# Five of eleven down units of each feed-forward block as seven block products instead of eight

### Which function is being tuned?

```python
def swiglu(h, w_gate, w_up, w_down):      # w_gate, w_up: 1024 x 2816, w_down: 2816 x 1024
    return (silu(h @ w_gate) * (h @ w_up)) @ w_down

for l in range(2):
    x = x + 0.5 * swiglu(rms_norm(x, norm_w[l, 0]), ffn_w_gate[l, 0], ffn_w_up[l, 0], ffn_w_down[l, 0])
    x = x + mixer_l(rms_norm(x, norm_w[l, 1]))
    x = x + 0.5 * swiglu(rms_norm(x, norm_w[l, 2]), ffn_w_gate[l, 1], ffn_w_up[l, 1], ffn_w_down[l, 1])
```

### What does the change do?

Down units 2, 3, 5, 6 and 8 of each feed-forward block are computed as a 2x2 by 2x2 block product in the Winograd form of Strassen's method: seven products (21 matmuls) in place of eight (24). It needs four sums of the left blocks (128 columns each) and four of the weight blocks (512 columns each). DVE makes both, ACT makes their high parts (`S_HI`, `T_HI`) and DVE their low parts. One weight sum is written over `raw`'s last block, so the unit's own split comes after the sums. Three of the products that the method adds go to banks 1 to 3, another to bank 0, and they are summed there over the five units; `seven_added` then puts these banks into `X`. The scale of each token's norm is now put on the up side before the product (`scale_up`), so that all that goes into `X` has the factor 0.5. The splits of the first two of these units (24 and 25) no longer run during the last gate and up pair, as their sums come first; some semaphores are merged.

```diff
+SEVEN = (2, 3, 5, 6, 8)
+N7 = len(SEVEN)
...
+        f_row, f_diag = at(R0, SEQ), at(R0 + SEQ, NT, P)
+        S_AT = [R0 + o for o in (512, 1536, 2560, 6144, 7168)]
+        S_SUM = [at(o + 512, 512) for o in S_AT]
+        S_HI, S_LO = [at_r(o, 512) for o in S_AT], [at_r(o + 512, 512) for o in S_AT]
+        T_AT = [XT0 + 3072, XT0 + 1536]
+        T_SUM, T_HI, T_LO = [at(o, 1536) for o in T_AT], [at_r(o, 1536) for o in (R0 + 4096, XT0)], [at_r(o, 1536) for o in T_AT]
+        V1, V2, V34 = at(XT0 + 1536, 512), at(XT0, 512), at(XT0 + 512, 2, 512)
...
+            def sums_hi(f, k):
+                act.wait_ge(S("summed"), 2 * N7 * f + k + 1)
+                A(S_HI[k], S_SUM[k], ACT.Copy).then_inc(S("sums_hi"), 1)
...
                 for c in range(PAIRS_F):
-                    hi(base + 2 * c + 4)
+                    if c < PAIRS_F - 1:
+                        hi(base + 2 * c + 4)
                     silu_gate(f, c)
-                    hi(base + 2 * c + 5)
+                    if c < PAIRS_F - 1:
+                        hi(base + 2 * c + 5)
                     prod_hi(f, c)
-                for j in range(26, 35):
-                    hi(base + j)
+                    if c in SEVEN:
+                        sums_hi(f, SEVEN.index(c))
+                for i in range(2, 13):
+                    if i in SEVEN:
+                        k = SEVEN.index(i)
+                        act.wait_ge(S("summed"), 2 * N7 * f + N7 + k + 1)
+                        hi(base + 22 + i)
+                        A(T_HI[k % 2], T_SUM[k % 2], ACT.Copy).then_inc(S("sums_hi"), 1)
+                    else:
+                        hi(base + 22 + i)
+                    if i == 11:
+                        act.wait_ge(S("seven_sums"), 4 * f + 1)
+                        A(V1, B[0][:], ACT.Copy).then_inc(S("p1_out"), 1)
                 if f < 3:
                     next_x(s + 1)
...
+                   bc(f_row.unsqueeze(1), [P, 2, SEQ]), ALU.mult).then_inc(S("gate_scaled"), 1)
+            def scale_up(f, c):
+                dve.wait_ge(S("silu_done"), PAIRS_F * f + c + 1)
+                g = gate[:, c % 2, :].rearrange("p (b n) -> p b n", n=SEQ)
+                link(TT(g, g, bc(f_row.unsqueeze(1), [P, 2, SEQ]), ALU.mult))
             def product(f, c):
                 n = PAIRS_F * f + c
                 dve.wait_ge(S("unit_done"), u_ffn[f] + 2 * c + 2)
-                dve.wait_ge(S("silu_done"), n + 1)
...
+            def left_sums(c, k):
+                a = prod[:, c % 2, :].rearrange("p (b n) -> p b n", n=P)
+                d = S_SUM[k].rearrange("p (b n) -> p b n", n=P)
+                link(TT(d[:, 0:2, :], bc(a[:, 3:4, :], [P, 2, P]), a[:, 1:3, :], ALU.subtract))
+                link(TT(d[:, 2, :], a[:, 2, :], d[:, 0, :], ALU.subtract))
+                TT(d[:, 3, :], a[:, 0, :], d[:, 2, :], ALU.subtract).then_inc(S("summed"), 1)
+            def left_lo(f, k):
+                dve.wait_ge(S("sums_hi"), 2 * N7 * f + k + 1)
+                TT(S_LO[k], S_SUM[k], S_HI[k].bitcast(f32), ALU.subtract
+                   ).then_inc(S("sums_lo"), 1)
+            def right_sums(f, k):
+                j = u_ffn[f] + 22 + SEVEN[k]
+                dve.wait_ge(S(f"raw_loaded{j % SLOTS}"), 16 * arrivals[j])
+                dve.wait_ge(S("unit_done"), u_ffn[f] + (22 if k < 2 else 23 + SEVEN[k - 2]))
+                b = raw[:, j % SLOTS, :].rearrange("p (b n) -> p b n", n=512)
+                t3 = T_SUM[k % 2].rearrange("p (b n) -> p b n", n=512)
+                link(TT(t3[:, 0:2, :], b[:, 1:3, :], bc(b[:, 3:4, :], [P, 2, 512]), ALU.add))
+                link(TT(t3[:, 2, :], t3[:, 1, :], b[:, 1, :], ALU.add))
+                TT(b[:, 3, :], t3[:, 2, :], b[:, 0, :], ALU.add).then_inc(S("summed"), 1)
+            def right_lo(f, k):
+                dve.wait_ge(S("sums_hi"), 2 * N7 * f + N7 + k + 1)
+                TT(T_LO[k % 2], T_SUM[k % 2], T_HI[k % 2].bitcast(f32), ALU.subtract).then_inc(S("sums_lo"), 1)
+            def seven_added(f):
+                c0, c1 = slice(0, 512), slice(512, 1024)
+                dve.wait_ge(S("p1_out"), f + 1)
+                STT(X[:, 0, c0], V1, 0.5, X[:, 0, c0], ALU.mult, ALU.add)
+                dve.wait_ge(S("seven_sums"), 4 * f + 2)
+                link(TT(V2, B[1][:], V1, ALU.subtract))
+                dve.wait_ge(S("seven_sums"), 4 * f + 4)
+                links[0] += 1
+                STT(X[:, 1, c1], B[3][:], 0.5, X[:, 1, c1], ALU.mult, ALU.add).then_inc(S("dve_chain"), 1)
+                link(TT(V34, banks[:, 2:4, :], bc(V2.unsqueeze(1), [P, 2, 512]), ALU.add))
+                STT(X[:, 1, c0], V34[:, 0, :], -0.5, X[:, 1, c0], ALU.mult, ALU.add)
+                STT(X[:, 1, c1], V34[:, 0, :], 0.5, X[:, 1, c1], ALU.mult, ALU.add)
+                links[0] += 1
+                STT(X[:, 0, c1], V34[:, 1, :], 0.5, X[:, 0, c1], ALU.mult, ALU.add).then_inc(S("dve_chain"), 1)
+                dve.wait_ge(S("dve_chain"), links[0])
...
                 for c in range(PAIRS_F):
                     scale_gate(f, c)
-                    lo(base + 2 * c + 4)
+                    if c < PAIRS_F - 1:
+                        lo(base + 2 * c + 4)
+                    scale_up(f, c)
                     product(f, c)
-                    lo(base + 2 * c + 5)
+                    if c < PAIRS_F - 1:
+                        lo(base + 2 * c + 5)
                     prod_lo(f, c)
-                for j in range(26, 35):
-                    lo(base + j)
-                factor = [half_rstd[:, t:t + 1] for t in range(NT)]
+                    if c - 1 in SEVEN:
+                        left_lo(f, SEVEN.index(c - 1))
+                    if c in SEVEN:
+                        left_sums(c, SEVEN.index(c))
+                for i in range(2, 11):
+                    if i in SEVEN:
+                        right_sums(f, SEVEN.index(i))
+                        lo(base + 22 + i)
+                        right_lo(f, SEVEN.index(i))
+                    else:
+                        lo(base + 22 + i)
+                lo(base + 33)
+                seven_added(f)
+                lo(base + 34)
+                factor = [0.5, 0.5]
...
+            def seven_products(base, f, k):
+                i = SEVEN[k]
+                j = base + i
+                begin(j)
+                pe.wait_ge(S("sums_lo"), 2 * N7 * f + N7 + k + 1)
+                pe.wait_ge(S("prod_lo"), PAIRS_F * f + i + 1)
+                if k == 0:
+                    pe.wait_ge(S("prod_ready"), PAIRS_F * (f + 1))
+                w = [ring[:, j % SLOTS, :].rearrange("p (b n) -> p b n", n=512) for ring in (whi, wlo)]
+                t = [a[k % 2].rearrange("p (b n) -> p b n", n=512) for a in (T_HI, T_LO)]
+                s_ = [a[k].rearrange("p (b n) -> p b n", n=P) for a in (S_HI, S_LO)]
+                a = lambda kk, tt: [h[:, 2 * i + kk, P * tt:P * tt + P] for h in (hTh, hTl)]
+                left = lambda n: [x[:, n, :] for x in s_]
+                base_, sum_ = (lambda n: [x[:, n, :] for x in w]), (lambda n: [x[:, n, :] for x in t])
+                products = ((a(1, 0), base_(2), 0), (left(2), sum_(2), 1), (left(1), sum_(0), 2), (left(0), sum_(1), 3),
+                            (a(0, 0), base_(0), D_BANK[0][0]), (left(3), base_(1), D_BANK[0][1]),
+                            (a(0, 1), base_(3), D_BANK[1][0]))
+                if k < N7 - 1:
+                    products = tuple(products[n] for n in (0, 4, 5, 6, 2, 3, 1))
+                for lh, rh, bank in products:
+                    own = bank < 4
+                    last = split_mm(B[bank][:], lh[0], lh[1], rh[0], rh[1], own and k == 0, own and k == N7 - 1)
+                    if own and k == N7 - 1:
+                        last.then_inc(S("seven_sums"), 1)
+                last.then_inc(S("unit_done"), 1)
             def down(stage, base, n_units, done_before=0, upto=None, hidden=None, fresh=None):
                 for i in range(done_before, n_units - 2 if upto is None else upto):
                     j = base + i
+                    if hidden is not None and i in SEVEN:
+                        seven_products(base, hidden // PAIRS_F, SEVEN.index(i))
+                        continue
                     wh, wl = slot(j)
                     begin(j)
                     if hidden is not None:
```

More of the change, by code:

```diff
@@ L174, in build_trunk @@
         XT0 = 2 * H1
+        with ExitStack() as over:
+            over.enter_context(nc.sbuf_tensor("hT_again", [P, XT0], f32r))
+            rounded = over.enter_context(nc.sbuf_tensor("rounded", [P, 2 * KD * SEQ + 8544], f32r))
         R0 = XT0 + 2 * KD * SEQ
@@ L185, in at, with at_r @@
             return v
+        def at_r(off, n):
+            return rounded[:, off - XT0:off - XT0 + n]
         cursor = [0]
@@ L252, in build_trunk @@
         s_dec = at(3584, PAIRS, 64)
-        sumsq4, sumsq, rstd, half_rstd = tiny(NT, 2), tiny(2), tiny(2), tiny(2)
+        sumsq4, sumsq, rstd = tiny(NT, 2), tiny(2), tiny(2)
```

(40 more changed lines are left out.)

### Where does the old version spend its time?

The page is one execution under the profiler, slowest core; times in us unless marked ns, Lnnn a source line. Parts: engine busy times, 40 slices in busy tenths (PEclk is TensorE's granted clock), DMA queues, the critical chain, the costliest instruction groups (busy, mean ns, idle before and its releaser), DMA issues.

```text
span 1094.6 us, 18956 instructions
## 1 busy us (share of the span) xinstructions
PE 1070.2 (98%) x8393; PEld 972.7 (89%) x8393; DVE 637.0 (58%) x783; ACT 513.2 (47%) x617; POOL 49.9 (5%) x32
## 2 busy tenths in 40 slices
PE   7999999999889999999999999999999999999998
PEld 7999988998778799998889999888788889999986
DVE  5755543699853585655447555445765647555542
ACT  6644433685673354444345444334565436444430
POOL 1000000110171000000000000001000000000000
PEclk9999999999998999999999999999999999999999
DMA  9855555253004275555537665554554475555531
GB/s 308 275 180 189 193 192 180 87 193 116 1 4 156 77 231 180 179 182 191 192 116 234 191 193 191 183 177 161 180 176 183 156 228 180 185 179 189 192 115 39
DMA packets 127194, 184.88 MB, mean 169 GB/s; under 512 B 4205, under 2 KB 101722, under 8 KB 126986
## 3 DMA queue, kind: packets, MB, share of 16 engines
q1 hardware_dynamic: 126368, 181.85, 51.2%
q0 software_dynamic: 448, 1.71, 0.5%
q10 hardware_dynamic: 298, 0.12, 0.0%
HBM read 182.62 MB, written 1.05 MB: 168 GB/s over the span
## 4 chain that ended last, share of the span: by engine, by line
PE 92%; DVE 3%; issue 2%; ACT 1%; DMA 1%; POOLq 0%; SPq 0%; POOL 0%; ACTq 0%; DVEq 0%
PE banks L1341 21%; PE banks L1342 20%; PE banks L1343 20%; PE banks L1382 7%; PE banks L1386 7%; PE banks L1383 7%; PE banks L1739 1%; PE banks L1465 1%; PE banks L1466 1%; PE banks L1467 1%; DVE wlo L884 1%; DMA raw<-in_ffn_w_up 1%; PE banks L1429 1%; PE banks L1962 1%; PE banks L1928 0%
## 5 line engine op out<-in xcount | busy, mean ns | idle before, releaser
L884 DVE TENSOR_TENSOR wlo<-raw,whi 128x2048 fp32r<-128x2048 f32 (+1 forms) x167 | 383.5, 2302 | 228.6 <-ACT whi L466 228.5
L466 ACT ACTIVATE whi<-raw 128x2048 fp32r<-128x2048 f32 (+1 forms) x171 | 324.1, 1907 | 381.1 <-PE banks L1343 240.6
L1341 PE MATMUL banks<-xTh,whi 128*128 128x256 f32 x1408 | 396.9, 282 | 1.2 <-DVE wlo L1006 0.9
L1342 PE MATMUL banks<-xTl,whi 128*128 128x256 f32 x1408 | 395.8, 281 | 0.0
L1343 PE MATMUL banks<-xTh,wlo 128*128 128x256 f32 x1408 | 395.8, 281 | 0.0
L1341 PEld LDWEIGHTS banks<-xTh,whi 128*128 128x128 f32 x1408 | 265.6, 189 | 2.4 <-issue 1.6
L1342 PEld LDWEIGHTS banks<-xTl,whi 128*128 128x128 f32 x1408 | 265.7, 189 | 0.0
L1343 PEld LDWEIGHTS banks<-xTh,wlo 128*128 128x128 f32 x1408 | 265.6, 189 | 0.0
L1382 PE MATMUL banks<-whi,hTh 128*128 128x512 f32 x336 | 133.1, 396 | 0.0
L1383 PE MATMUL banks<-wlo,hTh 128*128 128x512 f32 x336 | 132.4, 394 | 0.0
L1386 PE MATMUL banks<-whi,hTl 128*128 128x512 f32 x336 | 105.5, 395 | 0.0
(11 more groups left out here) (248 smaller groups left out, 994.9 us busy)
## 6 DMA issues: line engine op xcount, KB each, us to landing
raw<-in_ffn_w_up SPq DMA_DIRECT2D x44, 1024.0 KB, 5.4
raw<-in_ffn_w_down SPq DMA_DIRECT2D x44, 1024.0 KB, 4.9
raw<-in_ffn_w_gate SPq DMA_DIRECT2D x43, 1024.0 KB, 5.4
raw<-in_sg_w_in SPq DMA_DIRECT2D x16, 1024.0 KB, 5.5
raw<-in_ab_w_in SPq DMA_DIRECT2D x8, 1024.0 KB, 5.1
raw<-in_sg_w_out SPq DMA_DIRECT2D x8, 1024.0 KB, 5.0
raw<-in_ab_w_out SPq DMA_DIRECT2D x4, 1024.0 KB, 4.9
raw<-in_ab_w_in SPq DMA_DIRECT2D x2, 832.0 KB, 4.4
```

The source lines that it names most:

```text
L466: A(whi[:, j % SLOTS, 0:kt * width], raw[:, j % SLOTS, 0:kt * width], ACT.Copy).then_inc(S("hi_ready"), 1)
L884: TT(wlo[:, j % SLOTS, 0:n], raw[:, j % SLOTS, 0:n], whi[:, j % SLOTS, 0:n].bitcast(f32), ALU.subtract).then_inc(S("lo_ready"), 1)
L1341: mm(out_ap, lh, rh, start=first, stop=False)
L1342: mm(out_ap, lh, rl, start=False, stop=False)
```

### How long did it take before?

| what | value |
|---|---|
| median of 3 runs | 1093.26 us (1092.75 to 1097.58) |
| span of the profiled execution | 1094.6 us |
| PE busy | 1070.2 us, 98% |
| DVE busy | 637.0 us, 58% |
| ACT busy | 513.2 us, 47% |
| HBM read | 182.62 MB, 168 GB/s over the span |
| share of PE in the chain that ended last | 92% |
| matmuls of the down units' first nine (lines 1382, 1383, 1386) in that chain | 21% |

### What happened to the run time?

Run time went up by 3.5%.

The kernel became slower: 1132.41 us median (1130.23 to 1132.83, 4 runs) against 1093.61 us for the kernel before (now 4 runs), a ratio of 1.0348 with a 95% interval of 1.0327 to 1.037. The profiled execution has a span of 1130.9 us.

A forecast was written before the change was run, and what follows sets the result against it. TensorE bounds the down phase, but the change adds a serial DVE and ACT chain that makes it wait: 6.7 us per block against 3.5 saved, 4 x 3.2 + 15 = +28 us, so 1121 us, range 1105 to 1138.

The forecast's parts named there:

- 14.0 us of TensorE time saved: Down phases: 3 matmuls fewer in each of 20 units, 60 x 0.233 = 14.0 us, all of it on the path.
- A chain of 8.4 us for each changed unit: Down phase: sums, ACT's copy and splits in series against 4.9 us of TensorE; waits 6.7 us per block against 3.5 saved.
- 15 us at the ends of three blocks: Block ends before a stage: `seven_added` on DVE precedes the first update of `X`; transposes wait some 5 us, 15 in all.
- Room for the added sums in the gate and up phase: Gate and up phase: it has room for its sums; no time was added for it.
- The sum of +28 us: Whole kernel: 4 x 3.2 us for the blocks plus 15 us at block ends; slower by over 0.5% had 0.87.
- The other way that the prediction named: Down phases: ACT's copy and DVE's sums overlap, TensorE never waits, 1079 us; faster by over 0.5% had 0.07.

### Why was the prediction right in its direction and too low in its size?

The main cause of the slower time is the order of DVE's work in the down phases. For each changed unit, the weight sums, ACT's copy, the split of the unit and the split of the sums run strictly one after the other, 8.6 us against 4.9 us of TensorE work, and at the end of a block the addition of the banks lies between two splits, ahead of the update that the next stage needs. TensorE sat idle for 34.0 us in the four down phases, where it had hardly been idle before, and lost 11.4 us more while it worked, most of it at the half clock behind those waits. With nothing but DVE's order (and the place of one copy on ACT) changed in both places, the same work took 1086.44 us instead of 1132.41, below the 1093 us of the kernel before.

Point by point:

- **14.0 us of TensorE time saved.** Right. With the weight sums left out, TensorE's busy time in the four down phases fell from 261.5 to 247.9 us. Of these 14 us the changed kernel kept nothing, and the one with both orders changed kept 5.5 (261.5 to 256.0): 5.8 us of idle time were left in it, and its matmuls took 2.7 us more than 247.5, at a clock of 1.00; where these 2.7 us went is not shown.
- **A chain of 8.4 us for each changed unit, with waits before units 3 and 6 only, 6.7 us a block.** Right. The trace shows 8.6 us for the chain and 3.3 us before unit 3 in each block; before unit 6 there are 2.2 to 3.4. All eight make 24.3 us, where 26.8 were forecast. With the sums moved ahead of earlier splits and nothing else changed, these waits were gone, at the price of one of 0.7 us before unit 5 in a block, and the kernel took 1099.45 us. So it is the order, not the amount: DVE had the same 217 us of work in these phases. The sizes of the added operations could be read beforehand from DVE's rows in the kernel before (0.69 us at 512 columns, 1.22 at 1024, 2.29 at 2048). (The Trainium skill, "VectorE: DVE Perf Modes", in the section on the TRN2 errata, gives (N + 151) / 0.96 ns for a float32 addition of two tensors with N columns; the trace agrees, with 1220 ns at 1024 columns and 1752 at 1536, where the formula has 1224 and 1757.)
- **15 us at the ends of three blocks.** Right in its mechanism, too large: the waits were 1.97, 3.79 and 3.79 us, 9.6 us in all. The addition of the banks is seven operations and not six, but they overlap and took 5.1 us, not 6. And when DVE began it, TensorE still had 4.3 us of matmuls to do in the third block and 5.8 us in the first, which the prediction did not work out. With the addition moved ahead of the splits alone, the wait for `X` was gone in the third block and the kernel took 1113.74 us.
- **Room for the added sums in the gate and up phase.** Right. The stretch between the second and the third down phase, which is the gate and up phase of the third block, took 121.9 us before and 122.0 us after.
- **The sum of +28 us.** It was 11 us short of the measured +38.8, and the step that failed is that it has idle time only, and no term for TensorE's clock. Behind six of the eight waits of over 3 us the granted clock fell to 0.50, which is 1.2 GHz, and a matmul took 0.43 us instead of 0.233 for some 3.4 us. TensorE's busy time in the down phases was 259.0 us instead of 247.5: 11.4 us more. Of these, some 9.4 follow from the granted clock, by an estimate: in windows of 1 us it stands at half for 20.5 us of the four phases, and at 0.43 us a matmul in place of 0.233 a microsecond there loses 0.46. Where the other 2 us went is not shown. With both orders changed the clock was 1.00 in all four phases. So idle 34.0, minus 14.0, plus 11.4 gives the +31.4 us of the down phases. (The Trainium skill, "TensorE: Matmul & The Clock Gate", Part 1, says that the clock has a full and a half rate, that half is the default and that activity releases it; the trace agrees that there are these two rates, with 1.00 before the waits and 0.50 behind six of those of over 3 us.) In the down phases the missing term was hidden in part, by luck, by the idle time, forecast at 4 x 6.7 + 15 = 41.8 us and measured at 34.0: 28 - 7.8 + 11.4 = 31.6. The other way that the prediction named, in which ACT's copy and DVE's sums overlap, TensorE never waits and the time is 1079 us, is not what this kernel does; with both orders changed, which makes them overlap, 5.8 us of waits were left and the time was 1086.44 us.
- **What lies outside the down phases.** The prediction put nothing there. The remaining 7 us or so were not followed up by a run of their own, but the traces show most of them. In the profiled executions, the stretch between the first and the second down phase (the first mixer and the next gate and up phase) is 3.8 us longer (302.9 us against 299.0), and the start 0.9 us. This stretch has the same matmuls in both, and some 3 of the 3.8 us are the clock: in windows of 1 us it stands at half for 13.6 us before and 20.5 us after, in both kernels behind pauses of TensorE in this stretch, and the 6.8 us more lose 3.1 at the same 0.46. Over the six profiled kernels the stretch took from 293.7 to 302.9 us, with 3.4 to 20.5 us at half clock; without 0.46 of that time it is 292 to 293.5 us in all six (an estimate again). Why the clock falls there more often or for longer in one of them than in another stays open. And the profiled execution of the kernel before is itself some 3 us longer than the median, as device time lies 1.7 to 1.9 us over the span in every other execution on record.

### What carries over to other kernels?

Fewer matmuls pay only if what feeds them is ready in time: compare, unit by unit, the whole chain from the data's arrival to the first matmul with TensorE's time for that unit, not the engines' total busy times. DVE had room in total (56 of 76 us) and still held TensorE up, because its sums, another engine's copy and its splits were issued unit after unit; taking up the next unit's sums while the copy runs brought the loss of 39 us down to 6.5, and adding the banks ahead of two splits as well made it a gain of 6.5. And when a change brings waits of several microseconds into a phase where TensorE never paused, count the half-clock stretch behind them as well.

### What did the runs show of the hardware that was not expected?

- The half clock follows not every wait of like length. In the changed kernel it came after the waits of 3.30 us that ended at 535.04 and 733.41, and not after those of 3.28 and 3.29 us that ended at 158.53 and 1080.36. Waits of 1.97, 2.15 and 2.17 us left the clock at 1.00, but with only the sums moved earlier, one of 2.37 us (ended at 194.72) was followed by the half clock.
- One kernel's executions fall into groups that go with the granted clock. The kernel before took 1091.6 to 1093.1 us in 12 of the 19 runs made beside the experiments, at a mean clock of 0.995 to 0.998, and 1096.3 to 1098.2 in the other 7, at 0.990 to 0.994. The difference in clock, some 0.005 of 1094 us, makes about 5 us (an estimate from these clocks), which is the distance between the groups. The kernel with the banks added earlier has 1109 us at 0.99 and 1118 to 1120 at 0.98.
